# VectorE reads the turn bank inside the block choice and copies the compressed output behind it; one weight slot is split a stick-breaking step later

## The diff under test

In the block choice, VectorE's read of the second piece of the first window unit (`turn_low(1, 1)`) moves from behind the choice to its middle, after the tie mask. The copy of the compressed output out of its bank (`add_output(0)`) moves from ahead of the choice to behind it. In stick-breaking the slots that are split in steps 1 and 2 go from two and one to one and two.

```diff
-                def choose():
+                def choose(second_low):
...
                     link(dve.tensor_tensor(eqv, eqv, const("tie"), ALU.mult))
+                    second_low()
                     link(dve.tensor_tensor(gt[:, :, :], gt[:, :, :], eq[:, :, :], ALU.add))
...
                     if s == 2:
                         turn_low(1, 0)
+                        choose(lambda: turn_low(1, 1))
                         add_output(0)
-                        choose()
...
-                    if 2 <= s <= N:
+                    if 2 < s <= N:
                         turn_low(s - 1, 1)
...
-            SPLIT_IN_STEP = [1, 2, 1, 1, 1, 1, 1, 2, 3, 4, 4]
+            SPLIT_IN_STEP = [1, 1, 2, 1, 1, 1, 1, 2, 3, 4, 4]
```

## What the kernel has to compute

```python
# native sparse attention, per block of 128 queries
p = _masked_softmax(s_cmp, m)                    # compressed branch
o_cmp = einsum('bqgrn,bngd->bqgrd', p, v_cmp)
imp = p.sum(axis=3)                              # importance of the 16 key blocks
score = where(causal_blk, imp + where(forced, SEL_FORCE, 0.0), NEG_BIG)
_, sel = lax.top_k(score, 8)                     # the block choice
o = gi[..., 0:1] * o_cmp + gi[..., 1:2] * o_slc + gi[..., 2:3] * o_win

# stick-breaking attention, per block of 128 keys
l1mb = where(causal, log_sigmoid(-z), 0.0)
rest = within + after                            # sums of l1mb over later keys
a = where(causal, exp(log_sigmoid(z) + rest), 0.0)
out = einsum('bhqk,bhkd->bhqd', a, v)

merged = g_a * (o_gla @ w_br_gla) + g_b * (o_sb @ w_br_sb) + g_c * (o_nsa @ w_br_nsa)
x = x + merged @ w_out
x = x + square(relu(rms(x) @ w_up)) @ w_down
```

## The kernel as it stood

| | |
|---|---|
| time, median of 3 runs | 502.92 us (502.48 to 503.18) |
| the profiled execution | 503.26 us, span of its slowest core 501.5 us |
| spans of the 8 cores | 499.6 to 501.5 us, granted TensorE clock 0.996 to 1.000 |
| TensorE matmuls | 493.1 us busy, 98% of the span |
| VectorE | 357.1 us, 71% |
| ScalarE | 316.1 us, 63% |
| GpSimd | 91.6 us, 18% |
| chain that ended last | TensorE 80%, VectorE 9%, ScalarE 5%, DMA 3% |
| a product unit of six matmuls in that chain | 1.38 to 1.39 us |
| the longest waits of TensorE by line, in the whole span | L687 1.0, L303 0.9 and 0.8, L1996 0.8 (twice 0.4), L1615 0.6, L303 0.5 us |

### Profiler output for the unedited kernel

One profiled execution on the slowest core, in us unless ns is written; L12 is line 12 of the kernel. 1 busy time (PEld: TensorE's weight loads), 2 busy tenths in 40 slices (PEclk: granted clock), 3 DMA queues, 4 the chain that ended last, 5 costly groups with the idle time before them and its releaser, 6 DMA issues.

```text
span 501.5 us, 6869 instructions; the slowest of 8 cores (499.6 to 501.5 us)
## 1 busy us (share of the span) xinstructions
PE 493.1 (98%) x2522; PEld 407.8 (81%) x2522; DVE 357.1 (71%) x507; ACT 316.1 (63%) x458; POOL 91.6 (18%) x59
## 2 busy tenths in 40 slices
PE   7999999999999999999999999999999999999997
PEld 4998877788888888788788878887887677888885
DVE  3885779795524403728778677679898899999992
ACT  3955896995320133342352568798997679988880
POOL 1000100000004335555322129950000000000000
PEclk9999999999999999999999999999999999999999
DMA  8952566999233212252161249979899999999971
GB/s 230 314 186 105 151 195 175 319 283 308 93 98 102 77 50 65 87 152 81 41 166 47 84 75 286 311 225 308 274 321 291 339 338 284 341 339 320 317 246 42
DMA packets 30659, 101.17 MB, mean 202 GB/s; under 512 B 5649, under 2 KB 6161, under 8 KB 30626
## 3 DMA queue, kind: packets, MB, share of 16 engines
q1 hardware_dynamic: 30626, 100.74, 64.6%
HBM read 99.08 MB, written 0.60 MB: 199 GB/s over the span
## 4 chain that ended last, share of the span: by engine, by line
PE 80%; DVE 9%; ACT 5%; DMA 3%; issue 2%; SPq 1%; DVEq 0%; ACTq 0%
PE bank L303 61%; DMA xt<-xt 3%; PE bank L1640 3%; PE bank L1623 3%; DVE wl L280 2%; DVE xsum L972 1%; PE bank L319 1%; PE bank L1593 1%; ACT wh L268 1%; PE bank L1220 1%; DVE hL L965 1%; ACT ge L799 1%; PE bank L659 1%; PE bank L1597 1%; PE bank L657 1%
## 5 line engine op out<-in xcount | busy, mean ns | idle before, releaser
L280 DVE TENSOR_TENSOR wl<-stage,wh 128x1024 fp32r<-128x1024 f32 (+1 forms) x125 | 148.8, 1228 | 27.7 <-ACT wh L268 27.1
L268 ACT CAST wh<-stage 128x1024 fp32r<-128x1024 f32 (+1 forms) x140 | 142.0, 1045 | 33.0 <-PE bank L303 31.9
L303 PE MATMUL bank<-wh,hH 128*128 128x512 f32 (+3 forms) x272 | 105.7, 388 | 2.3 <-DVE hL L958 0.9
L303 PE MATMUL bank<-wh,hL 128*128 128x512 f32 (+3 forms) x272 | 102.8, 378 | 0.0
L303 PE MATMUL bank<-wl,hH 128*128 128x512 f32 (+3 forms) x272 | 102.5, 377 | 0.0
L280 POOL TENSOR_TENSOR wl<-stage,wh 128x1024 fp32r<-128x1024 f32 x30 | 72.1, 2417 | 29.3 <-ACT wh L268 27.9
L303 PEld LDWEIGHTS bank<-wh,hH 128*128 128x128 f32 x272 | 51.6, 190 | 12.2 <-DVE wl L280 1.9
L303 PEld LDWEIGHTS bank<-wl,hH 128*128 128x128 f32 x272 | 51.6, 190 | 8.8
L303 PEld LDWEIGHTS bank<-wh,hL 128*128 128x128 f32 x272 | 51.7, 190 | 6.6 <-issue 0.2
L303 PE MATMUL bank<-hH,wh 128*128 128x512 f32 x128 | 51.3, 401 | 0.0
L303 PE MATMUL bank<-hH,wl 128*128 128x512 f32 x128 | 50.0, 391 | 0.0
(11 more groups left out here) (340 smaller groups left out, 847.8 us busy)
## 6 DMA issues: line engine op xcount, KB each, us to landing
stage<-w_up SPq DMA_DIRECT2D x32, 512.0 KB, 18.1
stage<-w_down SPq DMA_DIRECT2D x32, 512.0 KB, 19.1
stage<-w_mg SPq DMA_DIRECT2D x24, 512.0 KB, 8.0
stage<-w_gv SPq DMA_DIRECT2D x8, 512.0 KB, 17.9
stage<-w_gk SPq DMA_DIRECT2D x8, 512.0 KB, 6.1
stage<-w_sk SPq DMA_DIRECT2D x8, 512.0 KB, 3.7
stage<-w_sv SPq DMA_DIRECT2D x8, 512.0 KB, 3.6
table<-bias_rev SPq DMA_DIRECT2D x8, 512.0 KB, 5.6
```

The lines of the kernel that those rows point to most:

```text
L268: ins = eng.copy(dst, src)
L280: eng.tensor_tensor(WL[x_.part][:, :, 0:n], staged(x_), WH[x_.part][:, :, 0:n].bitcast(F32), ALU.subtract).then_inc(w_low[x_.part], 1)
L303: last = pe.matmul(dst, lhs, rhs, start=(j == 0 and n == 0), stop=(j == g.nslots - 1 and n == 5))
```

## Timing with the edit

About level: a run takes 0.25% less time than it did.

The changed kernel takes 501.41 us (median of 8 runs, 501.12 to 501.62) where the kernel before took 502.54 us beside it (8 runs). The ratio is 0.9975 with a 95% interval of 0.9965 to 0.9985: 0.75 to 1.76 us faster. Ratios leave out the few runs, none of them here, in which the cores of one die showed a lower granted clock and the kernel took 520 us or more. The profiled execution took 501.62 us, and its slowest core, again core 7, spans 499.8 us.

A forecast was written before the change was run, and what follows sets the result against it. TensorE, busy in almost every slice, was taken to bound the kernel, so the change could pay only through its waits. Removing two, 0.76 + 0.57 = 1.33 us, gave a forecast of 501.6 us, between 500.9 and 502.7.

The forecast's parts named there:

- The first wait: Sparse attention, step 3: mask row's transpose starts 0.99 us after the matmul ahead; the wait goes whole, gaining 0.76 us.
- The second wait: Stick-breaking, third sum: starts 0.80 us after the matmul ahead, behind VectorE's low part; moving one slot gains 0.57 us.
- the gain should reach the end: Behind both waits: ScalarE and VectorE wait for TensorE and no transfer holds it up, so 1.33 us should arrive.
- the step that takes the slot should have room: Stick-breaking, step 2, which takes the moved slot: its wait is already none and ScalarE stood idle 0.75 us.
- The other side: Stick-breaking: two slots in step 2 delay arguments and logarithms; later sums wait 1 to 2 us, 504.0 us; slower 0.08.

## Review

### Why the forecast was right in direction and size, and where its sum was off

The forecast was 501.6 us, faster, from two waits of TensorE that the change removes, 0.76 and 0.57 us, with nothing lost behind them. The measured ratio is 0.9975 (0.9965 to 0.9985), that is 0.75 to 1.76 us faster. The medians are 1.13 us apart, where 1.33 was forecast. Two errors of the sum partly cancel in this, one gain put too low and two losses left out, and the kernel before came out at 502.54 us and not at the 502.92 us that the forecast started from; so it is in part luck that 501.41 lies so near 501.6. Below, the lead is how much earlier than in the kernel before TensorE starts the same matmul, counted from 236 us, on the cores whose traces hold every matmul.

- **The main cause: TensorE lost two waits for VectorE.** With the choice reordered alone, TensorE ran 0.75 to 0.76 us ahead behind the mask row's transpose; with the slot moved alone, it ran 0.66 to 0.79 us ahead behind the third stick-breaking sum; with both, 0.76 and then 0.71 us more. Each part works without the other, and together they add up.

- **The first wait (step: "the wait goes whole, 0.76 us") held.** The transpose starts 0.22 us after the matmul ahead of it instead of 0.99. The profile named the read of the turn bank as releaser, yet the read was only the last piece of VectorE's chain. With the read moved into the choice and the copy left ahead of it, TensorE gained 0.40 us and the releaser became the mask row: with the read, a reciprocal and a scaling of 0.44 us that stood between the choice and the read left the chain, which the forecast did not name. The copy's 0.60 us off the chain brought the rest. The read was charged 0.32 us of VectorE's time in the forecast; it costs 0.21 us, start to start.

- **The second wait (step: "0.80 - 0.23 = 0.57 us goes") was mis-sized, slightly.** The lead grew by 0.71 us. What was left out is the restart: the first matmul behind a wait takes 0.50 us and the next starts 0.34 us after it, where without a wait these are 0.39 and 0.22 to 0.23 us. It is VectorE's subtraction that counted: with ScalarE's cast back in its old step and only the subtraction later, the gain there was the same.

- **The step that failed: "the gain should reach the end".** Of 1.47 us gained at the two places, 0.5 us was given back, 0.24 us near 275 us and 0.25 us near 362 us, and 0.91 to 1.00 us was left. The forecast had looked for waits on transfers and found none; neither loss came from one.

- **The loss near 275 us** is a pause of 0.3 us in VectorE, between a scaling and the sum of an output, that is in every kernel with 614 VectorE instructions and in none with 613. TensorE's next turn starts 0.1 us after VectorE's read behind that sum has ended, and so comes 0.24 us later. The moved read has two waits ahead of it, and a semaphore instruction for one of them, at its new place as at its old one. But at the old place it took up the wait for the scaling; that wait now joins another one ahead of the low part of the values, which made one more semaphore instruction. With one of the two waits at the moved read placed behind it the stream had 613 again, the pause was gone from that place, and 1.15 to 1.24 us reached the end. The Trainium skill ("Perfetto Trace Analysis", Identifying Dependency Chains) says that an instruction that waits on several engines may get semaphore instructions ahead of it for the further conditions; the count of 105 instead of 104 such instructions in VectorE's trace agrees. That the pause goes with the extra semaphore instruction was shown; what the pause is was not. The idea that it comes of the earlier times is ruled out, since with the wait placed behind everything came as early and there was no pause. Whether the kernel before has it at another instruction, hidden behind one of VectorE's waits, stays open.

- **The loss near 362 us** answers to the forecast's "the step that takes the slot should have room". VectorE had the room; ScalarE did not. It had idle times of 0.75 and 0.39 us in the two following steps, but these were read from the old schedule: TensorE's own lead of 0.7 us took 0.77 us of them even with the cast left in its old place, and the moved cast added 0.95 us to the remaining 0.37. So ScalarE had no idle time left, and five steps on the exponents came about 0.1 us too late for the value products, with a restart of TensorE behind it. With the cast put back a step earlier, where ScalarE was idle 1.85 us in the changed kernel, the loss was gone and 1.17 to 1.30 us reached the end. With the slot moved alone, the loss was there just the same.

- **The other side,** later sums waiting 1 to 2 us behind the two slots of step 2, did not come: the sums of steps 3 to 7 start 0.23 us after the matmul ahead of them.

- **What stays open.** The times alone don't confirm the parts: 0.999 (0.9975 to 1.0005) for the choice alone, 0.9996 (0.9976 to 1.0015) for the slot alone. The parts rest on the traces, in which the same steps of the lead come on every core that could be compared.

### What to carry to other kernels

On an engine that is busy throughout, a wait is worth the start-to-start distance that shrinks, the restart of the pipeline included, and not the idle time alone; and the releaser that the profile names is only the last piece of a chain, so ask how long the whole chain ahead of it is. Then ask of every engine that the moved work touches, not only of the one whose wait was cured, how much idle time it has left in the steps that follow, once the gain itself has made the bottleneck ask for its results sooner. To see where a gain goes, subtract the starts of the same instructions in the two traces: it showed 0.24 and 0.25 us that neither the busy shares nor the times could.

### What was not expected of the hardware

One more semaphore instruction in VectorE's stream, with the same computing instructions around it, decided whether VectorE paused 0.3 us some 34 us later, at a place where it cost TensorE 0.24 us. The pause came at the same instruction on each of the eight cores (idle 0.32 to 0.34 us) and in each of the four kernels with that stream length. The same TensorE that needs 0.22 to 0.23 us per matmul of 512 columns needs 0.34 us for the first one behind a wait of 0.4 us.
